# Column tails by unit, later lower halves and a rebuilt sparse stage in a twelve-stage fp32 network on one core

### Which function is being tuned?

```python
# differential attention (8 heads, two 64-wide maps each)
p = jax.nn.softmax(logits, axis=-1)
diff = (p[:, :, 0] - lam * p[:, :, 1]).astype(v.dtype)
...
out = rms_norm(out, g_norm) * (1.0 - lambda_init)
return out.reshape(b, s, D_MODEL) @ w_o

# mixer: sparse attention on the 64 best keys of an indexer, and a gated short convolution
proj = u @ w_in[l]
...
q_a = apply_rope(q_a.reshape(b, seq_len, A_HEADS_2, A_HEAD_DIM_2), cos_a, sin_a)
k_a = apply_rope(k_a[:, :, None, :], cos_a, sin_a)[:, :, 0]
...
y_a = dsa_attention(q_a, k_a, v_a, q_i, k_i, w_i) @ w_a_out[l]
z = short_conv_causal(gate_c * conv_in, conv_w[l])
y_b = (gate_b * z) @ w_b_out[l]
merged = jax.nn.sigmoid(g_a) * y_a + jax.nn.sigmoid(g_b) * y_b
h = h + rms_norm_2(merged @ w_out[l], mix_post_g[l])
```

### What was edited?

- The two output products of the mixer load their weights in two units each of 512 by 512, where there were four of 512 by 256.
- In a tail, block 1 is walked unit by unit over both column halves, where all units were walked for the first column half and then all for the second. The order of splits, hand-over and statistics on ScalarE and VectorE is adapted to it.
- In the loops of the attention stages and of the mixer, VectorE makes the lower half of a unit one place later.
- Mixer: the doubled key copies on ScalarE go; TensorE makes the transposed keys twice, by matmuls with the identity into both halves of the partitions. The merged features come in four parts instead of three; their sum is formed on GpSimd instead of VectorE; the upper two parts lie in the buffer of the attention's output.
- Transposed probabilities: the first key block goes to half bank 7 and the second to 6 (they were 6 and 7). In the differential stage both lie in half bank 6, values are in 7, and the scaled output is formed on VectorE after the probabilities two jobs later.

The diff, cut to its core (hunks without context show only the changed lines):

```diff
@@ -197,8 +197,9 @@
                 units_cols(w, 2760, 8)
                 units_cols(w, 1736, 4)
                 units_cols(w, 1224, 2)
-                units_cols(ins["w_a_out_2"][0], 0, 4, 512)
-                units_cols(ins["w_b_out_2"][0], 0, 4, 512)
+                for name in ("w_a_out_2", "w_b_out_2"):
+                    for c0 in (0, 512):
+                        unit(ins[name][0], 0, 512, c0, 512)
                 units_rows(ins["w_out_2"][0], D)
             else:
                 w = ins["xattn_w_kv_2"][0]
@@ -393,18 +393,20 @@
-            def half_F(u, m, x, k0, bk):
+            def half_F(u, m, x, k0, bk, *events):
...
-                if m == 0:
+                if m % 2 == 0:
...
-                        mm = e.matmul(ps[:, m, :], w[wi][:, t, m * P:(m + 1) * P], x[ai][:, k0 + t, :],
+                        mm = e.matmul(ps[:, m % 2, :], w[wi][:, t, m * P:(m + 1) * P], x[ai][:, k0 + t, :],
...
-                    mm.then_inc(*psum_full.next(("unit", u)))
+                    events += (("unit", u),)
+                if events:
+                    mm.then_inc(*psum_full.next(*events))
@@ -484,9 +486,12 @@
-            def close(st, x, ready, done=(), between=()):
+            def close(st, x, ready, done=(), between=(), upper=None):
...
+
+                def source(s):
+                    return (upper, 2 * s - 4) if upper and s >= 2 else (x, 2 * s)
@@ -496,21 +501,21 @@
                     if s not in tail and (s, 1) not in done:
                         for b in range(NB):
                             ready(s, b)
-                            rows(u0 + s, x, b, 2 * s, psums[b], s == 0, False, [("unit", u0 + s)] if b else [])
+                            rows(u0 + s, source(s)[0], b, source(s)[1], psums[b], s == 0, False, [("unit", u0 + s)] if b else [])
                 left = [[s for s in tail if (s, b) not in done] for b in range(NB)]
                 for c in range(2):
                     for s in left[0]:
                         ready(s, 0)
-                        rows(u0 + s, x, 0, 2 * s, psums[0], s == 0, s == total - 1, [(st, "acc", 0, c)] if s == left[0][-1] else [], [c])
-                for c in range(2):
-                    for s in left[1]:
+                        rows(u0 + s, source(s)[0], 0, source(s)[1], psums[0], s == 0, s == total - 1, [(st, "acc", 0, c)] if s == left[0][-1] else [], [c])
+                for s in left[1]:
+                    for c in range(2):
                         if between:
                             between.pop(0)()
                         if c == 1 and s == left[1][-1]:
                             if st != STAGES[-1]:
                                 hand_on(st, 0)
                         ready(s, 1)
-                        rows(u0 + s, x, 1, 2 * s, psums[1], s == 0, s == total - 1,
+                        rows(u0 + s, source(s)[0], 1, source(s)[1], psums[1], s == 0, s == total - 1,
                              [("unit", u0 + s)] * c + [(st, "acc", 1, c)] * (s == left[1][-1]), [c])
                 for b in range(NB):
                     for c in range(2):
@@ -567,12 +572,16 @@
             def turn_p(st, n, slots, blocks):
                 soft = at[st].soft
                 e.wait_ge(*dve_step.at((st, "p", n)))
+                one = st == "c"
                 for kb in range(blocks):
-                    clear(6 + kb)
+                    bk, c0 = (6, 2 * P * kb) if one else (7 - kb, 0)
+                    if kb == 0 or not one:
+                        clear(bk)
                     for i in range(slots):
-                        tr = e.transpose(half(6 + kb)[:, i * P:(i + 1) * P], soft.p[:, n % 2, i, kb * P:(kb + 1) * P], ident[:, :])
-                    tr.then_inc(*turned.next((st, "p", n, kb)))
-                    emptied[6 + kb] = [(act_step, (st, "pT", n, kb))]
+                        tr = e.transpose(half(bk)[:, c0 + i * P:c0 + (i + 1) * P], soft.p[:, n % 2, i, kb * P:(kb + 1) * P], ident[:, :])
+                    if kb == blocks - 1 or not one:
+                        tr.then_inc(*turned.next((st, "p", n, kb)))
+                    emptied[bk] = [(act_step, (st, "pT", n, kb))]
 
             def heads_to_rows(st, n, b, values_of):
@@ -628,15 +637,15 @@
-                        clear(6)
+                        clear(7 if st == "c" else 6)
...
-                                    mm = e.matmul(half(6)[:, q * P:(q + 1) * P], a.soft.pT[:, n % 2, kb, q, :],
+                                    mm = e.matmul(half(7)[:, q * P:(q + 1) * P], a.soft.pT[:, n % 2, kb, q, :],
...
-                            emptied[6] = [(dve_step, (st, "o", n))]
+                            emptied[7] = [(dve_step, (st, "o", n))]
@@ -756,10 +765,11 @@
                             tr = e.transpose(half(4 + k)[:, t * P:(t + 1) * P], m.rope[:, b, c0 + t * P:c0 + (t + 1) * P], ident[:, :])
                         tr.then_inc(*turned.next((st, "q", b, k)))
                         emptied[4 + k] = [(act_step, (st, "q", b, k))]
-                    e.wait_ge(*act_step.at((st, "kk", b)))
-                    for k in range(2):
+                    for k, c0 in enumerate((512, 1152)):
                         clear(6 + k)
-                        e.transpose(half(6 + k)[:, 0:P], m.kk[:, b, k * P:(k + 1) * P], ident[:, :]).then_inc(*turned.next((st, "k", b, k)))
+                        for q in range(2):
+                            tr = e.matmul(half(6 + k)[64 * q:64 * q + 64, 0:P], m.rope[:, b, c0:c0 + 64], ident[:, :], start=True, stop=True)
+                        tr.then_inc(*turned.next((st, "k", b, k)))
                         emptied[6 + k] = [(act_step, (st, "k", b, k))]
 
                 for i in range(4):
@@ -809,12 +819,12 @@
-                        half_F(u0 + 19 + c, i, m.aT, 0, c)
+                        half_F(u0 + 19 + c // 2, 2 * (c % 2) + i, m.aT, 0, c, *[(st, "a", c)] * i)
...
-                        half_F(u0 + 23 + c, i, xT, 4, c)
+                        half_F(u0 + 21 + c // 2, 2 * (c % 2) + i, xT, 4, c, *[(st, "b", c)] * i)
...
-                    e.wait_ge(*x_lo_full.at((st, "merged", min(s, 2))))
-                close(st, xT, ready, between=[lambda b=b, t0=t0: mem_turn(b, t0) for b in range(NB) for t0 in (0, 4)])
+                    e.wait_ge(*x_lo_full.at((st, "merged", s)))
+                close(st, xT, ready, between=[lambda b=b, t0=t0: mem_turn(b, t0) for b in range(NB) for t0 in (0, 4)], upper=m.aT)
@@ -956,11 +966,11 @@
                 finish(st, 0)
                 for step in between:
                     step()
-                gather(st, 1, 0)
+                last = u0 + total + 3
+                hi_to(last - len(tail) + 1)
                 if st != STAGES[-1]:
                     hand_on(st, 0)
-                last = u0 + total + 3
-                hi_to(last - len(tail) + 1)
+                gather(st, 1, 0)
                 gather(st, 1, 1)
                 hi_to(last - len(tail) + 2)
                 finish(st, 1)
@@ -1164,11 +1176,6 @@
-                    e.wait_ge(*dve_step.at((st, "rope", b)))
-                    for k, c0 in enumerate((512, 1152)):
-                        for q in range(2):
-                            a = e.activation(m.kk[:, b, k * P + 64 * q:k * P + 64 * q + 64], m.rope[:, b, c0:c0 + 64], ACT.Copy)
-                    a.then_inc(*act_step.next((st, "kk", b)))
@@ -1215,14 +1222,14 @@
-                for c in range(8):
-                    hi_to(u0 + 23 + c)
-                    if c in (4, 5, 7):
-                        k = c - 4
-                        for q in ((k,) if k < 2 else (2, 3)):
-                            e.wait_ge(*dve_step.at((st, "y", q)))
-                            a = e.activation(xT[0][:, 2 * q:2 * q + 2, :], m.sigb[:, 2 * q:2 * q + 2, :], ACT.Copy)
-                        a.then_inc(*x_hi_full.next((st, "merged", min(k, 2))))
+                hi_to(u0 + 24)
+                for c in range(4):
+                    sl = slice(2 * c, 2 * c + 2)
+                    e.wait_ge(*pool_step.at((st, "y", c)))
+                    dst = xT[0][:, sl, :] if c < 2 else m.aT[0][:, 2 * c - 4:2 * c - 2, :]
+                    e.activation(dst, m.sigb[:, sl, :], ACT.Copy).then_inc(*x_hi_full.next((st, "merged", c)))
+                    if c % 2:
+                        hi_to(u0 + 25 + c // 2)
@@ -1413,16 +1420,21 @@
+                last = u0 + total + 3
+                lo_to(last - len(tail))
...
-                gather(st, 1, 0)
+                roomy = st in ("f0", "b", "f1", "f2")
+                if roomy:
+                    lo_to(last - len(tail) + 1)
...
-                last = u0 + total + 3
-                lo_to(last - len(tail) + 1)
+                if not roomy:
+                    lo_to(last - len(tail) + 1)
+                gather(st, 1, 0)
@@ -1516,16 +1528,23 @@
-                    turned_lo(a.aT, b, (st, "o", n), 2, 2 * g, (7,))
+                    turned_lo(a.aT, b, (st, "o", n), 2, 2 * g, (6,))
+
+                def outputs(n):
```

(68 more changed lines are left out.)

### What did one profiled run look like?

The page is one execution under the profiler, slowest core; times in us unless marked ns, Lnnn a source line. Parts: engine busy times, 40 slices in busy tenths (PEclk is TensorE's granted clock), DMA queues, the critical chain, the costliest instruction groups (busy, mean ns, idle before and its releaser), DMA issues.

```text
span 1984.0 us, 27272 instructions
## 1 busy us (share of the span) xinstructions
PE 1909.1 (96%) x11298; PEld 1649.1 (83%) x11298; DVE 1268.4 (64%) x1809; ACT 905.2 (46%) x1410; POOL 41.1 (2%) x62
## 2 busy tenths in 40 slices
PE   7999999979999998999999999999998999999998
PEld 5879887858888886988797988888878988888886
DVE  3667766556774667676565776577656857547763
ACT  3654443633443464444365444354445545445442
POOL 0000000000000000000000000000000000000000
PEclk9999999989999999999999999999999999999999
DMA  8626555534655642655573555476547325636551
GB/s 254 228 86 217 187 190 155 190 106 152 201 182 190 224 150 86 213 191 191 170 255 107 191 191 191 136 225 191 184 161 229 108 74 192 231 99 202 188 189 69
DMA packets 245953, 345.97 MB, mean 174 GB/s; under 512 B 9197, under 2 KB 211565, under 8 KB 245830
## 3 DMA queue, kind: packets, MB, share of 16 engines
q1 hardware_dynamic: 244816, 343.52, 52.5%
q10 hardware_dynamic: 918, 0.63, 0.1%
q0 software_dynamic: 96, 0.08, 0.0%
HBM read 343.07 MB, written 1.13 MB: 173 GB/s over the span
## 4 chain that ended last, share of the span: by engine, by line
PE 67%; DVE 6%; ACT 3%; issue 1%; POOL 1%; DMA 0%; DVEq 0%; POOLq 0%; ACTq 0%
PE bank L421 28%; PE bank L531 15%; PE bank L404 10%; PE bank L529 8%; DVE w_lo L1299 3%; PE bank L528 2%; ACT w_hi L909 1%; PE bank L435 1%; PE bank L583 1%; ACT c_p L1007 1%; PE bank L618 0%; PE bank L573 0%; PE bank L874 0%; POOL c_stats L1834 0%; DMA w_raw<-w_out 0%
## 5 line engine op out<-in xcount | busy, mean ns | idle before, releaser
L1299 DVE TENSOR_TENSOR w_lo<-w_raw,w_hi 128x1024 fp32r<-128x1024 f32 (+1 forms) x618 | 719.6, 1207 | 457.5 <-ACT w_hi L909 456.4
L909 ACT ACTIVATE w_hi<-w_raw 128x1024 fp32r<-128x1024 f32 (+1 forms) x618 | 611.3, 1041 | 483.1 <-PE bank L421 233.3
L531 PE MATMUL bank<-xT,w_hi 128*128 128x512 f32 x1512 | 538.7, 396 | 0.0
L529 PE MATMUL bank<-xT,w_lo 128*128 128x256 f32 x1728 | 446.4, 279 | 0.0
L529 PEld LDWEIGHTS bank<-xT,w_lo 128*128 128x128 f32 x1728 | 325.6, 188 | 18.7
L531 PEld LDWEIGHTS bank<-xT,w_hi 128*128 128x128 f32 x1512 | 283.7, 188 | 58.3
L421 PE MATMUL bank<-w_hi,xT 128*128 128x256 f32 (+2 forms) x1312 | 316.3, 331 | 14.1 <-DVE w_lo L1299 8.7
L404 PE MATMUL bank<-xT,w_hi 128*128 128x256 f32 x1536 | 287.3, 289 | 2.2 <-ACT b_silu_r L1111 2.2
L421 PEld LDWEIGHTS bank<-w_hi,xT 128*128 128x128 f32 x1312 | 225.4, 193 | 43.9 <-DVE w_lo L1299 8.5
L404 PEld LDWEIGHTS bank<-xT,w_hi 128*128 128x128 f32 x1536 | 242.4, 194 | 12.6 <-issue 6.3
L404 PE MATMUL bank<-xT,w_lo 128*128 128x256 f32 x768 | 218.9, 285 | 0.0
(11 more groups left out here) (281 smaller groups left out, 2031.1 us busy)
## 6 DMA issues: line engine op xcount, KB each, us to landing
w_raw<-ffn_w_gate_up SPq DMA_DIRECT2D x88, 1024.0 KB, 5.1
w_raw<-ffn_w SPq DMA_DIRECT2D x66, 1024.0 KB, 5.2
w_raw<-ffn_w_down SPq DMA_DIRECT2D x44, 1024.0 KB, 4.8
w_raw<-a_w_qkv SPq DMA_DIRECT2D x24, 1024.0 KB, 6.5
w_raw<-w_in SPq DMA_DIRECT2D x18, 1024.0 KB, 5.2
w_raw<-b_w_in SPq DMA_DIRECT2D x12, 1024.0 KB, 5.1
w_raw<-c_w_qkv SPq DMA_DIRECT2D x12, 1024.0 KB, 5.3
w_raw<-a_w_o SPq DMA_DIRECT2D x8, 1024.0 KB, 4.9
```

Source lines behind the costliest of these rows:

```text
L529: e.matmul(half(bk)[:, 0:S], w[1][:, t, cols], xT[0][:, t, :], start=False, stop=False)
L531: mm = e.matmul(half(bk), w[0][:, t, cols], xT_both[:, :, t, :], start=False, stop=t == tiles - 1)
L909: e.activation(w_hi[u % SPLIT_SLOTS][:, sl], raw[u % RAW_SLOTS][:, sl], ACT.Copy).then_inc(*w_hi_full.next((u, k)))
L1299: e.tensor_tensor(l, raw[u % RAW_SLOTS][:, sl], h.bitcast(F32), ALU.subtract).then_inc(*w_lo_full.next((u, k)))
```

### How long did it take before?

| what | before |
|---|---|
| median of 3 runs | 1988.39 us |
| profiled execution | 1985.76 us, span 1984.0 us |
| TensorE (PE) busy | 1909.1 us, 96% of the span |
| weight loads (PEld) busy | 1649.1 us, 83% |
| VectorE (DVE) busy | 1268.4 us, 64% |
| ScalarE (ACT) busy | 905.2 us, 46% |
| GpSimd (POOL) busy | 41.1 us, 2% |
| mean granted clock of TensorE | 0.988 of full speed |
| HBM traffic | 173 GB/s over the span |

### What was expected?

TensorE, busy for 96% of the span, was taken to bound the kernel. Terms of 6, 4, 6, 1.5 and 3.5 us sum to 21 us; 1988.4 less 21 gives 1967 us, between 1955 and 1982.

### What happened to the run time?

Faster: a run takes 1.0% less time than it did.

The changed kernel takes 1965.47 us (median of 4 runs, 1962.81 to 1965.97) against 1985.82 us before (median of 4, 1983.1 to 1988.5), a ratio of 0.9895 with a 95% interval of 0.9882 to 0.9907: about 20 us faster by the medians and 21 us by the ratio. The profiled execution of after took 1965.97 us.

What follows compares the result with a forecast made beforehand.

Steps and rivals of the forecast that it cites:

- TensorE bounds the program: Whole kernel: TensorE is busy for 96% of the span, so only its waits and lower-clock time can be won.
- Differential loop, 6 us back: Differential attention loop: TensorE is idle 8.8 us of 90 while VectorE waits; 6 us expected back.
- three reasons given: Differential loop: scaled output after the next probabilities, values a bank apart from probabilities, lower half a unit later; 6 us together.
- First stretch of the mixer, 4 us back: First sparse stretch: idle 6.4 us, 4.6 us of it waiting for key copies, which disappear; 4 us back.
- Second stretch, 6 us back: Second sparse stretch: idle 7.8 us, 4.6 us for merged features; four-part merge and probabilities' first block in bank 7 give 6 us.
- The clock, 3.5 us back on top: Both sparse stretches: clocks 0.97 and 0.89 miss 3.7 and 7.0 us; perhaps a third returns with shorter gaps, 3.5 us.
- the three terms of the mixer: Sparse stretches: 4 us from key copies, 6 us from merge and bank, 3.5 us from the clock.
- Plain attention loops, 1.5 us from bank waits: Plain attention loops: bank waits are 2.1 us, of which 1.5 us come back.
- Tails, nothing: Stage tails: little idle time to give, so nothing was counted.
- The way to a slower kernel: Every tail: block 1's first column half closes late, 15 us over eleven hand-overs, merge held up; about 1993 us; slower: 0.06.

### Why was the prediction right, and where its sum was not?

The forecast was 1967 us (1955 to 1982), and the measured time is 1965.5 us. The total was right to 2 us; of its terms some were right, one was more than twice too large, and gains that it did not count made up for that.

The main cause is that TensorE's waits were shortened: its idle time fell by 11.4 us of the 19.8 us between the two profiled executions. The largest single piece is an order of VectorE's work. In the differential attention VectorE stood idle for GpSimd's inverse root (5.7 us in seven waits) to scale an output that nobody needed yet, ahead of the probabilities that TensorE waited for. With that output moved behind the probabilities, and the half banks that this needs, the kernel took 1975.58 us, ratio 0.9951; with the same half banks and the output where it was, 1979.53 us, ratio 0.9985. The deferral is therefore worth about 6.7 of the 21 us, and the half banks without it 3.0 us (with a wide interval, 0.9975 to 0.9996). The mixer's rebuilding alone is worth 4.8 us (ratio 0.9976), the late lower halves alone 3.2 us (0.9984), and the new order of the tails nothing that could be measured: with it taken back, the changed kernel's ratio is 0.9900 against 0.9895.

- TensorE bounds the program, and only its waits and its low clock can be won: right. Its idle time fell by 11.4 us and its busy time by 8.4 us, with nearly the same products. The busy time fell most where the granted clock rose: 2.8 us in the first stage (0.98 to 1.00) and 2.9 us in the mixer's second stretch (0.89 to 0.97).
- Differential loop, 6 us back: right in size. The loop went from 90.0 to 83.4 us. Of three reasons given, the order behind GpSimd's root carried it. New banks without that order gave nothing in that stage (+0.3 us in the trace), and the late halves alone about 1 us. Behind the loop 2.8 us went back, 0.9 us of it in a new wait at the hand-over to the next stage and most of the rest at a lower granted clock (0.82, before 0.93), so the stage as a whole won 4.5 us.
- First stretch of the mixer, 4 us back because the key copies disappear: TensorE's idle time there fell by 4.0 us, but not at the keys alone. The 4.6 us of waiting for the copies went; the wait for the copy of the transposed keys behind them grew from 0.6 to 2.4 us; and a wait of 1.2 us for the attention's sums went too. Busy time rose by 0.8 us, so that the stretch won 3.2 us.
- Second stretch, 6 us back from the merge and a half bank: this is the term that was too large. It took away the whole of two waits, 4.6 us for the merged features and 1.4 us for a half bank. Idle time in the stretch fell by 2.5 us, because 2.4 and 1.2 us of these waits remained. With the mixer's rebuilding alone they were 0.8 and 2.9 us, in sum the same. The merged features now go from VectorE to GpSimd (1.3 to 1.7 us a sum, 0.69 us on VectorE before), to ScalarE and back to VectorE.
- The clock, 3.5 us back on top: about right. In the second stretch the granted clock rose from 0.89 to 0.97, and the same matmuls took 53.3 us instead of 56.2 us, which is 2.9 us. In the first it stayed at 0.97 and gave nothing. Both stretches together shortened by 8.6 us, where the three terms of the mixer asked for 13.5 us.
- Plain attention loops, 1.5 us from bank waits: the waits went, the time did not come. They fell from 2.1 to 0.7 us with the new half banks alone as well, and there the first stage won no more than in a trace that leaves it unchanged (1.8 against 2.0 us) and the second 0.1 us. The late lower halves brought about 2 us in the first stage. They also brought a wait of about 1.1 us for block 0's rows behind each of the two stages, which the forecast did not have.
- Tails, nothing: right as a net. With the tails alone the feed-forward and gated linear hand-overs won about 3.5 us in the trace, and the other stages gave back more than that.
- The way to a slower kernel (1.4 us behind the last product at eleven hand-overs, 15 us) is real but small: 0.9 us at the three attention hand-overs. The tails alone did make the kernel slower, by 3.4 us (ratio 1.0017), with the granted clock down to 0.985 in the slowest run.

So the mixer was over-counted by about 5 us, and the differential stage by 1.5 us. What made up for it in the traces is 4.0 us in the first stage, of which about 2 us belong to the one profiled execution of before, and 3.7 us in the first three feed-forward stages and the gated linear one, where nothing had been counted. That the total came out within 2 us is in part luck. The kernel before varies as well: 1985.82 us in the 4 runs that were compared, 1988.39 us in the 3 from which the forecast was reckoned, and 1984.46 us and 1982.94 us (medians of 24 and 17 runs) beside the experiments. Not tried: the deferral without the separate bank (it needs that bank), and the key copies or the merge alone.

### What carries over to other kernels?

An engine with one queue does what is listed next, ready or not. Look in the waits for short idle times of a helping engine on a third engine, and ask whether the work behind them is needed earlier than the work that waits; moving a late consumer two jobs back needed a half bank of its own and won most here. The Trainium skill's page PSUM — Partial Sum Buffer, section Engine vs sequencer instructions, states that the queues of ScalarE, VectorE and GpSimd are strictly first in, first out; the two VectorE timelines here agree, with 0.8 us of idle time ahead of work whose inputs were there. When a wait is taken away, count only as far as the next wait behind it: 4.6 us of key copies became 2.4 us of another copy, and what a freed half bank saved ahead of the merge came back at the merge.

### What did the runs show of the hardware?

The time of one and the same program goes with the granted clock, though not exactly. The 24 runs of the kernel before lie between 1980.78 us (clock 0.990) and 1989.66 us (0.986), and in the later 17 runs one at 0.994 took 1977.09 us and one at 0.988 took 1987.5 us; at one rounded clock, 0.989, the 24 runs still spread from 1983.8 to 1987.99 us. Within a trace the same work shows it too: 353 and 352 matmul records of the mixer took 56.2 us at 0.89 and 53.3 us at 0.97.

A stage can lose more than its new waits measure. With the tails alone the second plain attention stage took 3.3 us longer in the trace, where the new wait was 0.9 us. But that wait did not bring the clock down: between 1083 and 1104 us, ahead of it, the granted clock averaged 0.92, between the levels of 1.2 and 2.4 GHz, and behind it 1.00; TensorE had waited 1.0 and 0.8 us just before 1083 us, as it does at the same place in the kernel before, where the clock stayed at 1.00. No run here shows what made the difference.
